# Block products in the down projections of the last two feed-forward blocks of a hybrid decoder trunk

### What does this kernel compute?

```python
def swiglu(h, w_gu, w_down):
    g, u = jnp.split(h @ w_gu, 2, axis=-1)
    return (jax.nn.silu(g) * u) @ w_down

h = modulate(rmsnorm(x, ffn_norm_w[i, 0]), sh1, sc1)
x = x + FFN_HALF * g1[:, None, :] * swiglu(h, ffn_w_gu[i, 0], ffn_w_down[i, 0])
```

### What was edited?

In the blocks k = 2 and k = 3, output tiles 0 to 5 of the down projection are taken in three pairs (v = 0, 1, 2). Of the 22 contraction tiles, the tiles 8 to 21 are still multiplied plainly, 14 x 3 matmuls of 512 columns for each of the two output tiles, into banks 4 and 5. The first 8 contraction tiles of both output tiles are made as seven block products (2 x 2 blocks: two output tiles x two groups of four contraction tiles x two halves of tokens) in banks 0 to 3, each 4 x 3 matmuls of 256 columns. Output tiles 6 and 7 are as before.

The sums of blocks of tokens are made once for each of the two feed-forward blocks, at the start of the first pair: `down_whole` adds a_hi and a_lo for tiles 0 to 7 into `whole`, which lies where h_lo lies, makes four sums of its quarters, and `down_token_hi` and `down_token_lo` split them into h_hi and h_lo. The sums of blocks of weights are made in `raw` for each pair. The order of the six slabs of a pair in the stream is changed to 1, 2, 4, 5, 3, 0. The plain part is added to x first (`plain`), the joined blocks later (`blocked`), so there are two gated additions for each tile. The partial results lie in `side_parts` and `tmp`.

Apart from that, `blocked_scalar` is changed for k = 0 and 1: in the turn after the first blocked one, `keep_first` now stands before `times_hi` of the turn before, not behind it.

```diff
@@ blocked_before
-    return gates_before(k, i) + ups + u
+    downs = DOWN_PAIRS * sum(1 for q in DOWN_FFN if q < k)
+    return gates_before(k, i) + ups + downs + u
@@ blocked_scalar
+                elif k < 2 and i - 1 == BLOCKED_FROM[k]:
+                    keep_first(act, k, i, 0)
+                    times_hi(act, k, i - 1, 1)
                 else:
                     times_hi(act, k, i - 1, 1)
-            if start or not is_full(k, i - 1):
+                    keep_first(act, k, i, 0)
+            else:
                 keep_first(act, k, i, 0)
@@ new functions
+        def down_tensor(pe, k, n0, v):
+            n, m, u0 = n0 + 6 * v, down_before(k, v), 4 * DOWN_FFN.index(k)
+            p17, p26, p45, p3 = bank[0:4]
+            for t in range(2):
+                for q in range(2):
+                    l = n + 2 * t + q
+                    pe.wait_ge(w_lo, l + 1)
+                    for f in range(8 + 8 * q, FT if q else 16):
...
+                        mm = product3(bank[4 + t][:, :], w_hi_sb[:, l % RING, w], w_lo_sb[:, l % RING, w],
+                                      a_hi[:, f, :], a_lo[:, f, :], f == 8, f == FT - 1)
+                    mm.then_inc(slab_used, 1)
...
+            pe.wait_ge(s_lo, 2 * m + 1)
+            pe.wait_ge(joined, 5 * m)
+            block(p17, 0, 0, 0, quarter(a_hi, 0, 0), quarter(a_lo, 0, 0)).then_inc(part_done, 1)
+            block(p26, 0, 0, 1, quarter(a_hi, 1, 0), quarter(a_lo, 1, 0)).then_inc(part_done, 1)
+            pe.wait_ge(w_lo, n + 5)
+            pe.wait_ge(u_lo_ready, u0 + 1)
+            block(p26, 1, 2, 1, quarter(h_hi, 1, 1), quarter(h_lo, 1, 1)).then_inc(part_done, 1)
+            pe.wait_ge(part_kept, m + 1)
+            pe.wait_ge(u_lo_ready, u0 + 2)
+            block(p17, 1, 2, 0, quarter(h_hi, 0, 1), quarter(h_lo, 0, 1)).then_inc(part_done, 1)
+            pe.wait_ge(w_lo, n + 6)
+            pe.wait_ge(u_lo_ready, u0 + 3)
+            block(p45, 1, 3, 0, quarter(h_hi, 0, 0), quarter(h_lo, 0, 0)).then_inc(part_done, 1)
+            pe.wait_ge(s_lo, 2 * m + 2)
+            pe.wait_ge(u_lo_ready, u0 + 4)
+            block(p45, 0, 1, 0, quarter(h_hi, 1, 0), quarter(h_lo, 1, 0)).then_inc(part_done, 1)
+            block(p3, 0, 3, 1, quarter(a_hi, 1, 1), quarter(a_lo, 1, 1)).then_inc(slab_used, 2)
+
+        def down_whole(dve, k, n0):
+            dve.wait_ge(slab_used, RING + n0)
+            for q in range(0, DT, 2):
+                nc.vector.tensor_tensor(whole[:, q:q + 2, :], a_hi[:, q:q + 2, :], a_lo[:, q:q + 2, :],
+                                        ALU.add).then_inc(whole_sum, 1)
+            dve.wait_ge(whole_sum, u0 + 4)
+            nc.vector.tensor_tensor(w11, w12, w11, ALU.subtract).then_inc(whole_sum, 1)
+            dve.wait_ge(whole_sum, u0 + 5)
+            nc.vector.tensor_tensor(w12, w12, w22, ALU.add).then_inc(whole_sum, 1)
...
+        def down_scalar(act, k, n0, st, v):
+            a2, a1 = raw[:, n % RING, :], raw[:, (n + 1) % RING, :]
+            prep_hi(act, n0 // RING, 6 * v + 2)
+            prep_hi(act, n0 // RING, 6 * v + 3, DOWN_PLAIN)
+            act.wait_ge(raw_loaded[(n + 5) % RING], 16 * ((n + 5) // RING) + 16)
+            act.wait_ge(slab_used, RING + n + 1)
+            nc.scalar.activation(w_hi_sb[:, n % RING, :], a1, ACT.Copy).then_inc(s_hi, 1)
...
+            act.wait_ge(slab_used, RING + n + 2)
+            nc.scalar.activation(w_hi_sb[:, (n + 1) % RING, 0:HALF_SLAB], a2[:, HALF_SLAB:SLAB],
+                                 ACT.Copy).then_inc(s_hi, 1)
+            if v == 0:
+                for q in range(4):
+                    down_token_hi(act, k, q)
+            act.wait_ge(s_sum, 3 * m + 2)
+            act.wait_ge(slab_used, RING + n + 3)
+            nc.scalar.activation(w_hi_sb[:, (n + 2) % RING, :], a2, ACT.Copy).then_inc(w_hi, 1)
+            act.wait_ge(s_sum, 3 * m + 3)
+            act.wait_ge(slab_used, RING + n + 4)
+            nc.scalar.activation(w_hi_sb[:, (n + 3) % RING, :], a1, ACT.Copy).then_inc(w_hi, 1)
+            act.wait_ge(part_done, 6 * m + 1)
+            if v:
+                act.wait_ge(joined, 5 * m)
+            nc.scalar.activation(down_side[:, 1, :], bank[0][:, half[0]], ACT.Copy).then_inc(part_kept, 1)
+            act.wait_ge(part_done, 6 * m + 4)
+            prep_hi(act, n0 // RING, 6 * v + 6)
+            act.wait_ge(slab_used, RING + n + 6)
+            prep_hi(act, n0 // RING, 6 * v + 7, DOWN_PLAIN if v < DOWN_PAIRS - 1 else SLAB)
+            square(act, st, j)
+            square(act, st, j + 1)
+
+        def down_vector(dve, k, n0, st, gate, v):
...
+            prep_lo(dve, n0 // RING, 6 * v + 2)
+            prep_lo(dve, n0 // RING, 6 * v + 3, DOWN_PLAIN)
+            if v == 0:
+                down_whole(dve, k, n0)
...
+            nc.vector.tensor_tensor(a21, a21, a1[:, 0:HALF_SLAB], ALU.subtract).then_inc(s_sum, 1)
+            dve.wait_ge(s_hi, 2 * m + 1)
+            nc.vector.tensor_tensor(w_lo_sb[:, n % RING, :], a1, w_hi_sb[:, n % RING, :], ALU.subtract).then_inc(s_lo, 1)
+            plain(0)
+            dve.wait_ge(s_hi, 2 * m + 2)
+            nc.vector.tensor_tensor(w_lo_sb[:, (n + 1) % RING, 0:HALF_SLAB], a22,
+                                    w_hi_sb[:, (n + 1) % RING, 0:HALF_SLAB], ALU.subtract).then_inc(s_lo, 1)
+            dve.wait_ge(s_lo, 2 * m + 2)
+            dve.wait_ge(s_sum, 3 * m + 1)
+            nc.vector.tensor_tensor(a22, a22, a21, ALU.subtract).then_inc(s_sum, 1)
+            if v == 0:
+                down_token_lo(dve, k, 0)
+            dve.wait_ge(s_sum, 3 * m + 2)
+            a1_pair = a1.rearrange("p (b w) -> p b w", b=2)
+            nc.vector.tensor_tensor(a1_pair, a1_pair, a22.unsqueeze(1).broadcast_to([P, 2, HALF_SLAB]),
+                                    ALU.subtract).then_inc(s_sum, 1)
+            dve.wait_ge(w_hi, n + 5)
+            nc.vector.tensor_tensor(w_lo_sb[:, (n + 2) % RING, :], a2, w_hi_sb[:, (n + 2) % RING, :],
+                                    ALU.subtract).then_inc(w_lo, 1)
+            if v == 0:
+                for q in range(1, 4):
+                    down_token_lo(dve, k, q)
+            plain(1)
+            dve.wait_ge(w_hi, n + 6)
+            nc.vector.tensor_tensor(w_lo_sb[:, (n + 3) % RING, :], a1, w_hi_sb[:, (n + 3) % RING, :],
+                                    ALU.subtract).then_inc(w_lo, 1)
...
+            blocked(0)
+            blocked(1)
```

More of the change, by code:

```diff
@@ L134, in trunk @@
         h_hi = sb(ctx, "h_hi", [P, DT, T], F32R)
+        with ExitStack() as s:
+            whole = sb(s, "whole", [P, DT, T])
         h_lo = sb(ctx, "h_lo", [P, DT, T], F32R)
@@ L585, in last_tile_tensor, with project_tensor @@
                     mm.then_inc(half_done, 1)
-        def project_tensor(pe, n0, ktiles, spj, m_hi, m_lo, ready, st, stat_after):
-            for j in range(DT - 1):
+        def project_tensor(pe, n0, ktiles, spj, m_hi, m_lo, ready, st, stat_after, j0=0):
+            for j in range(j0, DT - 1):
                 if spj == 1 and j > 1:
@@ L605, in silu_tables, with project_scalar @@
             nc.scalar.preload_act_table_set("silu_and_others")
-        def project_scalar(act, n0, spj, st, last=False):
-            log_exp_tables()
-            for j in range(DT):
+        def project_scalar(act, n0, spj, st, last=False, j0=0):
+            if j0 == 0:
+                log_exp_tables()
+            for j in range(j0, DT):
                 for s in range(spj):
@@ L619, in project_scalar, with project_vector @@
                     square_half(act, st, 0)
-        def project_vector(dve, n0, spj, gate, st, last=False, mod0=None):
-            clear_sum(dve)
-            for j in range(DT):
+        def project_vector(dve, n0, spj, gate, st, last=False, mod0=None, j0=0):
+            if j0 == 0:
+                clear_sum(dve)
+            for j in range(j0, DT):
                 v = None if mod0 is None else mod0 + j // 2
@@ L1140, in blocked_vector, with quarter, down_before @@
                 times_lo(dve, k, i, 1)
+        w11, w12, w21, w22 = (whole[:, 0:4, half[0]], whole[:, 0:4, half[1]], whole[:, 4:8, half[0]],
+                              whole[:, 4:8, half[1]])
+        down_parts = side_parts[:, :, :, :].rearrange("p u n t -> p (u n) t")
+        down_side = tmp[:, 1, :].rearrange("p (b t) -> p b t", b=2)
+        def quarter(of, b, t):
+            return of[:, 4 * b:4 * b + 4, half[t]]
+        def down_before(k, v):
+            return blocked_before(k, BLOCKED_TO) + v
@@ new lines, in down_token_hi, with down_token_lo @@
+        def down_token_hi(act, k, q):
+            act.wait_ge(whole_sum, 8 * DOWN_FFN.index(k) + (7, 6, 5, 8)[q])
+            at = ((1, 1), (0, 1), (0, 0), (1, 0))[q]
+            nc.scalar.activation(quarter(h_hi, *at), quarter(whole, *at), ACT.Copy).then_inc(u_hi_ready, 1)
+        def down_token_lo(dve, k, q):
+            dve.wait_ge(u_hi_ready, 4 * DOWN_FFN.index(k) + q + 1)
+            at = ((1, 1), (0, 1), (0, 0), (1, 0))[q]
```

(21 more changed lines are left out.)

68 lines of the change are left out of this document (67 added, 1 removed).

### What does the profiler show before the change?

The page is one execution under the profiler, slowest core; times in us unless marked ns, Lnnn a source line. Parts: engine busy times, 40 slices in busy tenths (PEclk is TensorE's granted clock), DMA queues, the critical chain, the costliest instruction groups (busy, mean ns, idle before and its releaser), DMA issues.

```text
span 2055.6 us, 30011 instructions
## 1 busy us (share of the span) xinstructions
PE 2039.5 (99%) x11974; PEld 1767.6 (86%) x11974; DVE 1455.3 (71%) x2217; ACT 892.6 (43%) x1371; POOL 5.6 (0%) x34
## 2 busy tenths in 40 slices
PE   9999999999999999999999999999999999999998
PEld 7888888988788888888988889998889788999887
DVE  6788766688787754779866687995237976798333
ACT  4343332367666743343431344453125844444221
POOL 0000000000000000000000000000000000000000
PEclk9999999999999999999999999999999999999999
DMA  8645677434344423546577542334331114234322
GB/s 336 222 174 198 226 273 248 144 126 149 109 118 128 133 64 116 193 151 216 205 275 261 203 144 83 103 103 154 113 101 64 63 62 142 84 104 153 114 92 72
DMA packets 85430, 309.40 MB, mean 151 GB/s; under 512 B 9136, under 2 KB 12080, under 8 KB 82608
## 3 DMA queue, kind: packets, MB, share of 16 engines
q1 hardware_dynamic: 85008, 307.40, 43.6%
q10 hardware_dynamic: 288, 0.13, 0.0%
HBM read 296.88 MB, written 10.62 MB: 150 GB/s over the span
## 4 chain that ended last, share of the span: by engine, by line
PE 95%; DVE 2%; DMA 1%; issue 1%; ACT 0%; SPq 0%; DVEq 0%; ACTq 0%
PE bank L266 30%; PE bank L268 29%; PE bank L267 29%; PE bank L1356 1%; DMA raw<-w_stream 1%; PE bank L2011 1%; PE bank L1365 1%; PE bank L2046 1%; PE bank L2026 1%; DVE mod_raw L348 1%; PE bank L1360 1%; DMA mod_raw<-w_mod 0%; PE bank L1347 0%; PE bank L1344 0%; ACT w_hi_sb L256 0%
## 5 line engine op out<-in xcount | busy, mean ns | idle before, releaser
L266 PE MATMUL bank<-h_hi,w_hi_sb 128*128 128x512 f32 (+1 forms) x1832 | 647.0, 353 | 3.0 <-DVE h_lo L495 1.5
L268 PE MATMUL bank<-h_hi,w_lo_sb 128*128 128x512 f32 (+1 forms) x1832 | 638.7, 349 | 0.0
L267 PE MATMUL bank<-h_lo,w_hi_sb 128*128 128x512 f32 (+1 forms) x1832 | 638.6, 349 | 0.0
L261 DVE TENSOR_TENSOR w_lo_sb<-raw,w_hi_sb 128x1024 fp32r<-128x1024 f32 (+1 forms) x280 | 331.0, 1191 | 122.5 <-ACT w_hi_sb L256 122.4
L266 PEld LDWEIGHTS bank<-h_hi,w_hi_sb 128*128 128x128 f32 x1832 | 347.3, 190 | 52.5 <-issue 8.0
L268 PEld LDWEIGHTS bank<-h_hi,w_lo_sb 128*128 128x128 f32 x1832 | 347.2, 189 | 44.7
L267 PEld LDWEIGHTS bank<-h_lo,w_hi_sb 128*128 128x128 f32 x1832 | 347.6, 190 | 41.8 <-issue 0.2
L266 PE MATMUL bank<-a_hi,w_hi_sb 128*128 128x512 f32 (+1 forms) x1096 | 377.1, 344 | 2.4 <-ACT up_parts L923 2.0
L268 PE MATMUL bank<-a_hi,w_lo_sb 128*128 128x512 f32 (+1 forms) x1096 | 376.0, 343 | 0.0
L256 ACT ACTIVATE w_hi_sb<-raw 128x1024 fp32r<-128x1024 f32 (+1 forms) x280 | 280.2, 1025 | 145.8 <-PE bank L268 141.4
L267 PE MATMUL bank<-a_lo,w_hi_sb 128*128 128x512 f32 (+1 forms) x792 | 289.8, 366 | 0.0
(11 more groups left out here) (275 smaller groups left out, 2571.5 us busy)
## 6 DMA issues: line engine op xcount, KB each, us to landing
raw<-w_stream SPq DMA_DIRECT2D x356, 512.0 KB, 4.0
mod_raw<-w_mod SPq DMA_DIRECT2D x144, 512.0 KB, 4.8
x_rows<-x_trunk SPq DMA_DIRECT2D x8, 1024.0 KB, 7.0
x_trunk<-x_rows SPq DMA_DIRECT2D x8, 1024.0 KB, 7.9
sums<-sums_rows SPq DMA_DIRECT2D x7, 1024.0 KB, 9.1
decays<-decay_rows SPq DMA_DIRECT2D x8, 768.0 KB, 4.2
first_mod<-w_mod SPq DMA_DIRECT2D x10, 512.0 KB, 15.6
first_mod<-w_first SPq DMA_DIRECT2D x3, 1024.0 KB, 19.0
```

What stands on the lines that cost most here:

```text
L261: nc.vector.tensor_tensor(w_lo_sb[:, s, 0:width], raw[:, s, 0:width], w_hi_sb[:, s, 0:width], ALU.subtract).then_inc(w_lo, 1)
L266: nc.tensor.matmul(ps, s_hi, m_hi, start=start, stop=False)
L267: nc.tensor.matmul(ps, s_hi, m_lo, start=False, stop=False)
L268: return nc.tensor.matmul(ps, s_lo, m_hi, start=False, stop=stop)
```

### How long did it take before?

| | |
|---|---|
| median of three runs | 2056.97 us |
| the profiled execution | 2057.33 us, of which 2055.6 us are the span of its profile |
| PE busy | 2039.5 us (99%) |
| weight loads (PEld) busy | 1767.6 us (86%) |
| DVE busy | 1455.3 us (71%) |
| ACT busy | 892.6 us (43%) |
| granted clock of PE, mean | 0.999 |
| loads | 309.40 MB, 151 GB/s |

### What was predicted before the run?

TensorE bounds the kernel, busy 2039.5 of 2055.6 us. Block products -4.80, first-pair waits +6.88 and the moved copy -0.2 give +1.9 us on the median 2056.97: 2058.9, range 2056.0 to 2061.5.

### Did it help?

The edit hardly moved the run time (+0.18%).

The changed kernel takes 2060.44 us at the median of 20 runs (2057.63 to 2061.34), beside 2056.08 us (2055.34 to 2057.56) for the kernel before on the same chip: ratio 1.0018, 95% interval 1.0012 to 1.0025, some 3.7 us slower (the medians are 4.4 apart). That is, by the ratio, just inside the 0.2% that I called no change, 1.5 us above the 2058.9 forecast and within its range. The profiled execution took 2060.50 us, of which 2058.8 us are its span (before: 2057.33 and 2055.6).

The account below looks back on a forecast made before the run.

Parts of the forecast that it names:

- The paces and PE's gain: Down projections: matmuls of 512 columns take 0.2267 us, of 256 0.1200; TensorE saves 0.80 us a pair, 4.80 in all.
- Pairs two and three: Later pairs of each down projection: without token work, no TensorE wait and no loss; smallest margin 1.3 us.
- The estimate by the Trainium skill's figure: Down projections: about 2.5 ns fixed cost a matmul would save 1.19 us a pair, 7.1 in all; profile rows preferred.
- The two waits: First pair of each block: TensorE waits for low parts of S and X, losing 3.44 us a block, 6.88 in both.
- The moved copy: Blocks 0 and 1, second blocked turn: copying earlier gains nothing in block 0 and some 0.2 us in block 1.
- Rival (1): First pair: VectorE holds each operation until the one before ends, 4.1 us more, +6.0, 2063.0; chance 0.13.
- (2): First pair: X's low part comes in time and TensorE keeps all its gain, 2052.0, faster by 0.24%; chance 0.06.
- (3): Blocks 0 and 1: the moved copy pays fully, -2.3 instead of -0.2, 2056.8; chance 0.08.
- Rival (4): First pairs: the 2.2 us wait drops TensorE's clock to 1.2 GHz, blocks 5 to 7 doubled, +8.6, 2067.5; chance 0.03.
- The Trainium skill's warning: First-pair wait: idle gaps between bursts of matmuls can bring the low clock back; cited beside the clock rival, no size given.
- My sum: Whole kernel: block-product gain, first-pair waits and moved copy together give +1.9 us, 2058.9, slower by 0.09%; chance 0.70.

Follow-up runs that it names:

- e4: Changed kernel with VectorE's first-pair queue reordered so that what TensorE wants first is made first, clears merged: 2050.80 us, ratio 0.9975 to the kernel before.
- e8: Changed kernel with one pair of output tiles in block products instead of three, in both blocks: 2063.32 us, +6.6 over the kernel before.
- e6: Changed kernel with the first pair's plain addition of tile 1 put behind X's low part, shortening TensorE's wait: 2057.91 us, +1.2 over the kernel before.
- e5: Changed kernel with an extra VectorE clear ahead of X's low part in each first pair, lengthening TensorE's wait: 2060.66 us, +4.0 over the kernel before.
- e11: The same kernel as e5, measured again beside the changed kernel on one chip: 2059.70 us, +3.8 over the kernel before.
- e2: Kernel before with only the copy in blocks 0 and 1 moved: 2056.25 us, ratio 1.0002 to the kernel before.
- e9: The changed kernel itself, unaltered, measured again: 2059.78 us, +3.9 over the kernel before.

### Why was the prediction right, and where it was off?

**The paces and PE's gain: right.** Pairs two and three of block 2 start at 1462.29, 1491.43 and 1520.57 with the next: 29.14 us a pair, forecast 29.12, before 29.92. That is 0.78 a pair where I had 0.80; e4 and e8 give 0.78 too. At the low clock the 256-column matmuls stand 0.213 apart, 256 columns at 1.2 GHz with nothing added.
The estimate by the Trainium skill's figure of 2.5 ns a matmul (TensorE: Matmul & The Clock Gate, section "Wait — 56ns, not 53.3ns?"; 1.19 a pair) does not hold for these matmuls. The Trainium skill says in the same section that the fixed part shows only at the higher clock, and the 0.213 agrees with that; at the higher clock the fixed part is 13 ns here.

**The two waits: right.** Between two starts the gaps were 1.085 and 2.345 us where 0.120 is the pace, and each restart took 0.222: 0.965 + 2.225 + 2 x 0.102 = 3.39 us a block, forecast 3.44. The whole first pair took 32.49 us (1429.80 to 1462.29), forecast 32.56. The stage of block 2 is 1.04 longer than before (115.99), where 3.44 - 2.40 = 1.04 was forecast. e6, e5, e11 and e4 moved the queue by known amounts, and PE followed each within 0.02 us.

**Pairs two and three: right.** PE waits for nothing in them in the changed kernel.

**The moved copy: right in block 1, open in block 0.** 0.2 forecast, 0.14 measured in block 1, and e2's median shows nothing. PE's idle is back at 150.03 and 944.92 in e9, forecast 149.3 and 945.0. In the changed kernel's own profile it is back at 945.02 (0.65 us), but in block 0 there is none near 149.3 and one of 0.69 us at 156.51. The late transfer that was to hold block 0 is late in some executions and not in others, so that it holds the gain at nothing was not shown.

**Rival (1), the queue held: no.** The in-place token sums kept the short pitch: 1.14 apart, or 1.26 where one waits for the last (1440.49, 1441.75). Rivals (2) and (3) did not come either: PE waited in the first pair, and the copy alone (e2) left the median where it was.

**Rival (4), the clock: the mechanism is real, its size and its chance were wrong.** This is the step that failed. I gave it 3%, for the reason that ten microseconds at 8.50 busy had kept the full clock; a slow stretch was there in 6 of 7 profiled executions with the gap. The 1.50 us that are missing in that row are one idle:

```profile
16.61 0.60 PE L679 MATMUL bank<-ones 128*128 128x128 f32 x3 [1.50 <-ACT rstd L404]
```

So the row showed that an idle of 1.50 us had done nothing in one execution, as the 1.4 us of e6 did nothing in its profile. The idle that I forecast was over 2 us, and for that it was no evidence. The price was wrong as well: I let all of blocks 5 to 7 run at the low clock in both blocks, 4.3 us each. It was 1.5 us, from 3.4 us near half the pace, starting 0.3 to 1.6 us after the restart, and in 6 of 14 stages, which is +1.3 us an execution and not +8.6. The Trainium skill's warning, in the same page's section "HAM oscillation — how this bites in real kernels", was right in kind: an idle of 2.06 us between matmuls brought the low clock back, in some executions. My sum, +1.9, and 1.3 make +3.2; the medians of the changed kernel were +3.9 and +4.4 over before.

**What stays open.** Some 0.3 us of the remainder is common to kernels with and without gaps and is not explained. Part of every comparison is noise outside these stages: the first matmul of block 0's down projection comes at 266.5 to 268.8 in the profiles, in no order that follows the kernels, and the span ends 7.1 to 8.3 us after the last matmul. The range of 2056.0 to 2061.5 held the time by luck: its upper part was there for the held queue, which did not come, and my sum alone is 1.5 us short. "Within 0.2%" came out with 0.18% by the ratio and 0.21% by the medians, which is luck as well. Why the low clock follows in one execution and not in the next was not settled, nor why no profile has one in both blocks; only the gap's length and its filling were varied. Between the idles of 1.4 and 1.5 us, which had no slow stretch behind them in the profiles, and 2.06 us, nothing was tried.

### What carries over to other kernels?

When a change replaces matmuls by sums, lay out the whole queue of the engine that makes the sums, step by step with starts, and look at what stands in front of each result that TensorE wants next; here the order of that queue, with one short step fewer, decided between 3.7 us lost and 5.2 us won. Put first what is wanted first, and behind it whatever only has to be done at some time. Count a TensorE idle of 2 us in a busy stretch as more than its own length.
